# Split rounded products in both halves of an expert stage, with three rotating buffers of weight halves

**Trace summary.** How to read it: one execution, slowest core, us unless ns; L and a number is a source line. 1 busy time by engine, 2 the same in 40 slices (tenths; PEclk the granted TensorE clock), 3 DMA queues, 4 the chain that set the end, 5 groups by cost and what they waited for, 6 DMA issues and landing times.

```text
span 1526.1 us, 14941 instructions
## 1 busy us (share of the span) xinstructions
PE 1326.2 (87%) x5257; PEld 898.3 (59%) x5257; DVE 762.4 (50%) x1066; ACT 460.4 (30%) x789; POOL 99.0 (6%) x153
## 2 busy tenths in 40 slices
PE   4999999788589999999917999999849999999970
PEld 4878787466445555555515787756634555555540
DVE  2133343556545344334454878777654444344446
ACT  2122332343002222222303656637201222222220
POOL 0001010100100000000030000000110000000003
PEclk8999999899689999999957999999959999999995
DMA  9321211000669999999950210100066999999944
GB/s 305 110 83 56 80 59 56 0 0 0 221 213 344 356 354 355 365 359 349 315 183 29 83 55 29 56 28 0 9 240 234 354 360 357 354 352 356 355 167 165
DMA packets 98940, 295.64 MB, mean 194 GB/s; under 512 B 6948, under 2 KB 33572, under 8 KB 98886
## 3 DMA queue, kind: packets, MB, share of 16 engines
q1 hardware_dynamic: 87366, 252.96, 46.4%
q0 software_dynamic: 6912, 25.17, 5.0%
q10 hardware_dynamic: 4608, 16.78, 2.7%
HBM read 271.82 MB, written 23.07 MB: 193 GB/s over the span
## 4 chain that ended last, share of the span: by engine, by line
PE 81%; DVE 9%; issue 3%; POOL 2%; DMA 2%; ACT 2%; SPq 1%; POOLq 0%; ACTq 0%; DVEq 0%
PE ps L1580 29%; PE ps L1373 13%; PE ps L1375 12%; PE ps L1374 12%; PE ps L1428 2%; PE ps L1561 2%; DVE wl L964 1%; PE ps L1451 1%; POOL arena L546 1%; DVE stats L939 1%; PE ps L1368 1%; POOL rstd L489 1%; PE ps L1440 1%; PE ps L1522 1%; PE ps L1416 1%
## 5 line engine op out<-in xcount | busy, mean ns | idle before, releaser
L1580 PE MATMUL ps<-ring,arena 128*128 128x512 f32 x1024 | 456.8, 599 | 5.8 <-DVE arena L1096 5.8
L1580 PEld LDWEIGHTS ps<-ring,arena 128*128 128x128 f32 x1024 | 193.9, 192 | 225.9 <-issue 223.6
L1373 PE MATMUL ps<-wh,xh 128*128 128x512 f32 (+1 forms) x384 | 144.8, 377 | 27.6 <-DVE wl L964 15.8
L1375 PE MATMUL ps<-wl,xh 128*128 128x512 f32 (+1 forms) x384 | 138.2, 360 | 0.0
L1374 PE MATMUL ps<-wh,xl 128*128 128x512 f32 (+1 forms) x384 | 137.9, 359 | 0.0
L1373 PE MATMUL ps<-xh,wh 128*128 128x512 f32 x288 | 116.1, 403 | 3.2 <-DVE wl L811 3.0
L1100 DVE TENSOR_TENSOR arena<-arena,ps 128x512 f32<-128x512 f32 x32 | 22.0, 687 | 193.3 <-ACT arena L662 193.3
L1375 PE MATMUL ps<-xl,wh 128*128 128x512 f32 x288 | 113.1, 393 | 0.0
L1374 PE MATMUL ps<-xh,wl 128*128 128x512 f32 x288 | 112.9, 392 | 0.0
L1373 PEld LDWEIGHTS ps<-wh,xh 128*128 128x128 f32 x384 | 74.1, 193 | 46.5 <-issue 37.6
L682 ACT CAST wh<-ring 128x1024 fp32r<-128x1024 f32 x64 | 63.7, 1043 | 122.0 <-DMA ring<-in_l_moe_w_out 120.7
(11 more groups left out here) (213 smaller groups left out, 2020.2 us busy)
## 6 DMA issues: line engine op xcount, KB each, us to landing
ring<-in_l_moe_w_in SPq DMA_DIRECT2D x128, 1024.0 KB, 7.2
ring<-in_l_moe_w_out SPq DMA_DIRECT2D x64, 1024.0 KB, 8.1
ring<-in_l_w_in SPq DMA_DIRECT2D x22, 1024.0 KB, 5.2
near<-arena ACTq DMA_DIRECT2D x32, 512.0 KB, 7.5
ring<-in_l_w_o SPq DMA_DIRECT2D x10, 1024.0 KB, 4.8
ring<-in_l_mem_wkv SPq DMA_DIRECT2D x4, 1024.0 KB, 12.5
rows<-xrow SPq DMA_DIRECT2D x8, 512.0 KB, 11.1
xrow<-in_x SPq DMA_DIRECT2D x4, 512.0 KB, 5.2
```

What stands on the lines that cost most here:

```text
L1373: t_.matmul(dst, hi, moving_hi, start=first, stop=False)
L1375: return t_.matmul(dst, hi, moving_lo, start=False, stop=last)
L1580: ins = t_.matmul(ps[0:CAP, 2 * par + half, :], xgT[:, par, kk, :], w[:, k, half * 512:(half + 1) * 512], start=(kk == 0), stop=(kk == KD ...
```

**Starting point.**

| what | value |
|---|---|
| median of 3 executions | 1525.95 us (1525.43 to 1529.1) |
| the profiled execution's own time | 1527.81 us |
| its span in the trace | 1526.1 us |
| busy share of PE, DVE, ACT | 87%, 50%, 30% |
| data moved | 295.64 MB, mean 194 GB/s |
| packets of the queue with the weights | 252.96 MB, 46.4% of 16 engines' span |
| f32 products of the first product (L1580) | 456.8 us busy, x1024 |
| rounding a row tile of 128x1024 on ACT (L682) | 1043 ns each, x64 |
| copy of 128x512 from PSUM on DVE (L1096) | 0.68 us each |

**Task.**

```python
h = jnp.einsum('ncd,ndf->ncf', xb, w_in[chunk_exp])
h = jax.nn.silu(h[..., :EXPERT_FF]) * h[..., EXPERT_FF:]
yb = jnp.einsum('ncf,nfd->ncd', h, w_out[chunk_exp]).reshape(-1, d)
```

**Patch.** Both products take the split form. The rows of an expert are also kept as a high and a low part (`xgTh`, `xgTl`), in the space of `mixT`. ACT rounds each whole chunk of 128x2048 from the ring into one of three buffers of high halves, DVE subtracts into one of three buffers of low halves, and it is this subtraction that now frees the ring slot (`chunks_used`); TensorE reads the buffers alone and counts in `chunk_mm`, on which ACT waits before it writes a buffer again. ACT applies Silu in one operation where it applied Sigmoid and DVE multiplied twice. ACT alone copies both halves of the output rows. The first three roundings and the first subtraction stand ahead of the first expert's rows, and the work on gates and slots moves behind the first step.

```diff
-        mixT = sb("mixT", [P, MIX_TILES, S])
+        with nc.sbuf_tensor("mixT", [P, MIX_TILES, S], F32) as mixT:
+            pass
+        xgTh, xgTl = sb("xgTh", [P, 2, KD, CAP], F32R), sb("xgTl", [P, 2, KD, CAP], F32R)
+        sb("mixT_rest", [P, MIX_TILES * S - 4 * KD * CAP])
...
-        out_h = [wh_f[:, 0:D], wh_f[:, D:2 * D], xh_f[:, 2 * D:3 * D], xh_f[:, 3 * D:4 * D]]
-        out_l = [wl_f[:, 0:D], wl_f[:, D:2 * D], xl_f[:, 2 * D:3 * D], xl_f[:, 3 * D:4 * D]]
-        hTh, hTl = (f[:, 0:2 * FK * CAP].rearrange("p (i k n) -> p i k n", i=2, k=FK) for f in (xh_f, xl_f))
+        out_h, out_l = ([f[:, 0:D], f[:, D:2 * D]] for f in (wh_f, wl_f))
+        wq_h, wq_l = ([w, x[:, 0:PIECE * D], x[:, PIECE * D:2 * PIECE * D]] for w, x in ((wh_f, xh_f), (wl_f, xl_f)))
+        hTh, hTl = (m[:, :, :].rearrange("p i (k n) -> p i k n", k=FK) for m in (mem_h, mem_l))
...
-                def half0(par, e):
-                    act.wait_ge(xt_mm, 2 * e + 1 + layer * 2 * E)
-                    a.copy(xgT[:, par, 0:4, :], ps[:, 7, :].rearrange("p (k n) -> p k n", k=4)).then_inc(xt_a, 1)
-
-                def silu_gate(par, e):
-                    act.wait_ge(chunks_used, first_done(BASE_MOE[layer], e))
...
-                def out_half(par, e):
-                    act.wait_ge(chunks_used, second_done(BASE_MOE[layer], e))
+                def rows_high(par, e):
+                    act.wait_ge(xt_mm, e + 1 + layer * E)
+                    a.copy(xgTh[:, par, :, :], ps[:, 6:8, :].rearrange("p b (k n) -> p (b k) n", k=4)).then_inc(xt_a, 1)
+
+                def silu(par, e):
+                    act.wait_ge(chunk_mm, first_done(layer, e))
+                    a.activation(sgb[:, par, :], ps[:, 2 * par, :], ACT.Silu).then_inc(sg_a, 1)
...
+                def hidden_high(par, e):
+                    act.wait_ge(ht_mm, e + 1 + layer * E)
+                    a.copy(hTh[:, par, :, :], ps[:, 6, :].rearrange("p (k n) -> p k n", k=4)).then_inc(hTh_a, 1)
+
...
-                    a.copy(yo[:, par, 0:512], ps[:, 4, :]).then_inc(y_a, 1)
+                    a.copy(yo[:, par, :], ps[:, 4:6, :].rearrange("p b n -> p (b n)")).then_inc(y_a, 1)
                     act.wait_ge(y_a, e + 1 + layer * E)
-                    act.wait_ge(y_v, e + 1 + layer * E)
...
-                def out_high(e, k, last=False):
-
-                    n0, s = (BASE_MOE[layer] + E * STEP - CB, 0) if last else (BASE_MOE[layer] + 2 * CA, e)
-                    n = n0 + k // PIECE
+                def high(q, s=0):
+
+                    n = BASE_MOE[layer] + q
                     act.wait_ge(landed[slot_of(n)], 16 * s + loaded(n))
-                    if not isinstance(e, int) or e > 0:
-                        act.wait_ge(chunks_used, second_done(BASE_MOE[layer], e - 1))
-                    a.copy(out_h[k], ring_rows(n)[:, k % PIECE, :]).then_inc(out_h_a, 1)
-
-                def step(par, s):
-                    out_high(s, 0)
-                    out_high(s, 1)
-                    silu_gate(1 - par, s + 1)
-                    out_high(s, 2)
-                    out_high(s, 3)
-                    if not isinstance(s, int) or s < E - 2:
-                        half0(par, s + 2)
-                    out_half(par, s)
-
-                half0(0, 0)
-                silu_gate(0, 0)
-                half0(1, 1)
+                    if q >= 3:
+                        act.wait_ge(chunk_mm, STEP * s + (q - 2 + layer * E * STEP))
+                    a.copy(wq_h[q % 3], ring[:, slot_of(n), :]).then_inc(wq_a, 1)
+
+                def step(par, s, last=False):
+                    q = CA
+                    high(q + 3, s)
+                    hidden_high(par, s)
+                    high(q + 4, s)
+                    high(q + 5, s)
+                    silu(1 - par, s + 1)
+                    high(q + 6, s)
+                    if not last:
+                        rows_high(par, s + 2)
+                    high(q + 7, s)
+                    out_rows(par, s)
+                    if not last:
+                        high(q + 8, s)
+
+                act.wait_ge(chunks_used, BASE_MOE[layer])
+                for q in range(3):
+                    high(q)
+                a.preload_act_table_set("silu_and_others")
+                rows_high(0, 0)
+                for q in range(3, 6):
+                    high(q)
+                silu(0, 0)
+                high(6)
+                rows_high(1, 1)
                 step(0, 0)
                 step(1, 1)
                 with act.Fori(0, (E - 4) // 2) as i:
                     step(0, 2 * i + 2)
                     step(1, 2 * i + 3)
-                step(0, E - 2)
-                for k in range(FK):
-                    out_high(E - 1, k, last=True)
-                out_half(1, E - 1)
+                step(0, E - 2, last=True)
+                hidden_high(1, E - 1)
+                out_rows(1, E - 1)
 
...
+                v_.tensor_copy(placed, ps[:, 5, 0:(TT + 1) * E]).then_inc(placed_v, 1)
...
-                def half1(par, e):
-                    dve.wait_ge(xt_mm, 2 * e + 2 + layer * 2 * E)
-                    v_.tensor_copy(xgT[:, par, 4:8, :], ps[:, 6, :].rearrange("p (k n) -> p k n", k=4)).then_inc(xt_v, 1)
+                def rows_low(par, e):
+                    dve.wait_ge(xt_a, e + 1 + layer * E)
+                    v_.tensor_tensor(xgTl[:, par, :, :], ps[:, 6:8, :].rearrange("p b (k n) -> p (b k) n", k=4),
+                                     xgTh[:, par, :, :].bitcast(F32), ALU.subtract).then_inc(xt_v, 1)
 
                 def activate(par, e):
                     dve.wait_ge(sg_a, e + 1 + layer * E)
-                    v_.tensor_tensor(hact[:, par, :], hact[:, par, :], ps[:, 2 * par, :], ALU.mult).then_inc(sg_v, 1)
-                    dve.wait_ge(sg_v, e + 1 + layer * E)
                     v_.tensor_tensor(hact[:, par, :], hact[:, par, :], ps[:, 2 * par + 1, :], ALU.mult).then_inc(h_v, 1)
 
-                def hT_evac(par, e):
-                    dve.wait_ge(ht_mm, e + 1 + layer * E)
-                    turned = ps[:, 6, :].rearrange("p (k n) -> p k n", k=4)
-                    v_.tensor_copy(hTh[:, par, :, :], turned).then_inc(hTh_v, 1)
-                    dve.wait_ge(hTh_v, e + 1 + layer * E)
-                    v_.tensor_tensor(hTl[:, par, :, :], turned, hTh[:, par, :, :].bitcast(F32), ALU.subtract).then_inc(ht_v, 1)
-
-                def out_low(e, k, last=False):
-                    n = (BASE_MOE[layer] + E * STEP - CB if last else BASE_MOE[layer] + 2 * CA) + k // PIECE
-                    dve.wait_ge(out_h_a, FK * e + k + 1 + layer * FK * E)
-                    v_.tensor_tensor(out_l[k], ring_rows(n)[:, k % PIECE, :], out_h[k].bitcast(F32), ALU.subtract).then_inc(out_l_v, 1)
-
-                def out_half(par, e):
-                    dve.wait_ge(chunks_used, second_done(BASE_MOE[layer], e))
-                    if not isinstance(e, int) or e > 1:
-                        dve.wait_ge(y_st[par], 8 * (e - par) + layer * 8 * E)
-                    v_.tensor_copy(yo[:, par, 512:1024], ps[:, 5, :]).then_inc(y_v, 1)
-
-                def step(par, s):
-                    hT_evac(par, s)
-                    out_low(s, 0)
-                    out_low(s, 1)
+                def hidden_low(par, e):
+                    dve.wait_ge(hTh_a, e + 1 + layer * E)
+                    v_.tensor_tensor(hTl[:, par, :, :], ps[:, 6, :].rearrange("p (k n) -> p k n", k=4),
+                                     hTh[:, par, :, :].bitcast(F32), ALU.subtract).then_inc(ht_v, 1)
+
+                def low(q, s=0):
+
+                    n = BASE_MOE[layer] + q
+                    dve.wait_ge(wq_a, STEP * s + (q + 1 + layer * E * STEP))
+                    v_.tensor_tensor(wq_l[q % 3], ring[:, slot_of(n), :], wq_h[q % 3].bitcast(F32), ALU.subtract).then_inc(chunks_used, 1)
+
+                def step(par, s, last=False):
+                    q = CA
+                    low(q + 3, s)
+                    hidden_low(par, s)
+                    low(q + 4, s)
+                    low(q + 5, s)
                     activate(1 - par, s + 1)
-                    out_low(s, 2)
-                    out_low(s, 3)
-                    if not isinstance(s, int) or s < E - 2:
-                        half1(par, s + 2)
-                    out_half(par, s)
-
-                half1(0, 0)
-                for group in range(2, TABLES):
-                    table(layer, group)
+                    low(q + 6, s)
+                    if not last:
+                        rows_low(par, s + 2)
+                    low(q + 7, s)
+                    if not last:
+                        low(q + 8, s)
+
+                low(0)
+                rows_low(0, 0)
+                low(1)
+                table(layer, 2)
+                low(2)
+                table(layer, 3)
+                for q in range(3, 6):
+                    low(q)
+                activate(0, 0)
+                low(6)
```

(130 more changed lines are left out.)

**Predicted.** The prediction took the bound to move from TensorE to DMA, at 20.1 us a step. Gains of 6 + 10 - 3 = 13 us a layer, 26 us in all, gave 1500 us, range 1484 to 1526.

**After the run.** New time over old: 0.9742, so faster.

| what | before | after |
|---|---|---|
| median | 1526.35 us (4 executions) | 1487.32 us (4 executions, 1483.46 to 1491.69) |
| ratio, with its 95% interval | | 0.9742 (0.9711 to 0.9774) |
| span of the profiled execution | 1526.1 us | 1484.1 us |
| busy share of PE, DVE, ACT | 87%, 50%, 30% | 85%, 67%, 50% |

A forecast was written before the change was run, and what follows sets the result against it.

The forecast's parts named there:

- TensorE's work, forecast at 17.8 us a step: Expert steps: with the first product as 48 split matmuls, 10.9 us for 14.1, TensorE would need about 17.8 us a step.
- The terms for DVE: Expert steps: 12 subtractions at 1.2 us plus about 2.7 us from PSUM, 17 us a step, which fits.
- for ACT: Expert steps: about 15.5 us a step by 1.04 us a row tile, which fits.
- The slower way that the prediction named: Expert steps: three-buffer chain loses its turn, TensorE pauses, clock falls; step 21.1 us, program 1545 us; chance of slower 0.11.
- The DMA engines are already at 0.99 with 365 GB/s: Expert steps: 7.34 MB at 365 GB/s takes 20.1 us, so DMA becomes the bound; gain 0.4 us a step.
- 6 us a layer: Expert steps: the gain of 0.4 us a step, summed over a layer.
- Chunks are asked for earlier, 10 us a layer.: A layer's first expert: subtraction frees slots, so about three chunks of 3.4 us are requested earlier, gaining 10 us a layer.
- A longer start, the work on gates and slower copies, 2 to 3 us a layer.: Layer edges: longer first-expert start, DVE's gates work behind the first step, slower last-row copy; loss 2 to 3 us.
- 6 + 10 - 3 = 13 us: Per layer: 6 us from steps plus 10 from earlier chunk requests less 3 at the edges; 26 us in all.

**Why the time came out as it did, and where the prediction missed.**

The prediction was 1500 us, 26 us less than before, with a range from 1484 to 1526; 1487.3 us was measured, 39 us less. The direction and the range held, but three of the terms were wrong: the steady steps gained far more than forecast, the earlier loads gained nothing and the start of a layer lost more. That the sum lies in the range is luck, as these errors partly cancelled.

**The main cause.** TensorE's work in a step got shorter, and TensorE still sets the step. Before, the first product of an expert was 16 f32 matmuls of 0.857 us (eight records from 467.16 to 470.59 us are four of them), 13.7 us; after, it is 48 matmuls of 0.228 us, 10.9 us. A step, from one expert to the next, fell from 20.53 to 18.17 us in the mean of twelve. It is 0.4 us longer than the work says, because TensorE waits about 0.5 us a step for a low half. That TensorE's work is the bound is shown from both sides: with 16 matmuls fewer in the first product of the kernel after, the step fell to 16.8 to 17.2 us and then settled at 17.8 us, and with half of every weight chunk loaded it stayed at 18.0 to 18.3 us. Three split matmuls take 0.68 us, less than the 0.857 us of one in f32. The Trainium skill, FP8 and Floating Point Precision, TensorE Precision Notes, says that a true FP32 product takes four passes; the trace comes near that, with 0.857 / 0.228 = 3.8.

**TensorE's work, forecast at 17.8 us a step.** Near the measured 18.2, though its terms do not add up to it: 20.52 us less 14.1 for the f32 product plus 10.9 for the split one gives 17.3, as the f32 records were priced at 0.44 us each where they fill 0.43; with 13.7 us for the product it is 17.7. The terms for DVE (forecast 17 us; 43 of 50 us busy, 15.7 us of 18.2) and for ACT (15.5; 39 of 50 us, 14 of 18.2) were near. The slower way that the prediction named, pauses of TensorE in each step that lower its clock, did not come: the pauses of 0.5 us left the granted clock at 1.00, and the chain of rounding, subtraction and matmul kept its turn in the three buffers.

**"The DMA engines are already at 0.99 with 365 GB/s", hence a step of 20.1 us and 6 us a layer.** This step failed. A busy share near 1 did not mean that the engines could move no more (why it stood so high at that rate is not shown): a share of 1.02 came with 401 to 405 GB/s in the kernel after, and with half of the first product left out of the kernel before, the engines moved a flat 412 GB/s while the work waited for chunks. The true floor is 7.34 MB / 412 GB/s = 17.8 us a step, just under TensorE's 18.2. Twelve steady steps of layer 0 gained 28.4 us, and all steps and the end together 34 us, where 6 were forecast. What told the two readings apart stood in the trace before: a chunk was asked for only when TensorE freed a slot, and TensorE was busy for 50.00 of 50 us, so it never waited for a landing. The Trainium skill, DMA: Bandwidth & Descriptors, Bandwidth, gives 425 GB/s for one core that loads 16 MB while its neighbour is idle, and about 358 GB/s for each of two that stream at once. This program runs on one core, and its 412 GB/s lie near the first. A step by that 425 would be an estimated 17.3 us.

**"Chunks are asked for earlier, 10 us a layer."** This step failed too. The earlier requests came (a DMA share of 0.77 for 0.46 from 420 to 430 us), but no gain came of them: with only half of each chunk loaded in the experts' loop, the second and third steps were the same. A layer starts slower instead. The first turning of hidden values comes 6.0 us later in layer 0. TensorE stands there for 5.15 us, until DVE has subtracted the low half of the second expert's rows behind tables and chunks in its queue, and from 440 to 450 us the granted clock is 0.76, where it was 1.00. That the order of DVE's work is the cause is read from the trace alone and wasn't tried.

```profile
448.34 0.77 PE L1389 MATMUL ps<-xh,xgTh 128*128 128x512 f32 x1 [5.15 <-DVE xgTl L1114]
```

**"A longer start, the work on gates and slower copies, 2 to 3 us a layer."** The mechanism was named and mis-sized: the first turning came 6.0 us later and the third step took 7.8 us more (28.4 for 20.5), 13.8 us together. The work on gates and slots and the scaling of rows, 8.5 us of DVE behind the first step, made TensorE stand for 7.80 us in the third step and cost it clock as well; before, the same work on gates ran beside an f32 product that needed nothing from DVE; moving 6 us of it ahead, into a stretch where DVE was idle, cut the third step from 28.4 to 20.15 us and the program to 1471.7 us.

In sum, a layer was forecast at 6 + 10 - 3 = 13 us. It brought 34.3 (twelve steady steps 28.4, the second step, the last one and the end 5.9) - 13.8 = 20.5 us in layer 0 and 18.4 in layer 1.

**What to carry to other kernels.**

A DMA share near 1 isn't a ceiling: look whether the work waits for landings, and cut the work between them once to see the rate that the engines reach when they are really the bound. When a change makes another engine feed every matmul, small work on that engine that was hidden before can stand in the path; look for a place where the engine idles. Price a stop of TensorE with its clock: here 6 us of work cost 8.2.

**What the runs showed of the hardware.**

- The 16 DMA engines of one core moved 412 GB/s, steady over 200 us, in packets of 3.8 KB in the mean, in the f32 kernel with half of its first product; the changed one without a third of it gave the same number over 100 us. The DMA share was 0.67 at 229 GB/s, 0.98 at 356, 1.02 at 401 to 405 and 1.03 at 412.
- The granted clock was 0.52 in the 10 us in which TensorE stood for most of 7.8 us, and its matmuls were then 0.43 us apart, at the level of 1.2 GHz; later they were 0.23 us apart at 1.00, the level of 2.4 GHz. Pauses of about 0.5 us in each step left it at 1.00.
- A rounding copy on ACT of 128x2048 took 1.91 us, against 2 x 1.04 for two of 128x1024, and the subtraction on DVE 2.28 us against 2 x 1.22.
